# A streaming-encoder layer on eight cores: split float32r products replaced by plain float32 ones

### What does this kernel compute?

```
mod = silu(c) @ ada_w + ada_b;  shift, scale, gate = split(mod, 3)
h = rms_norm(x, g_norm) * (1 + scale) + shift
proj = h @ w_in                      # D_IN = 4880 columns
qa, ka, va, ga, qb, kb, vb, gb, za, zm = split_columns(proj)
ya = sliding_window_attention(qa, ka, va, sinks) * silu(ga)      # chunks of 64, window 128
log_alpha = log_sigmoid(za @ w_alpha + b_alpha) / 16             # rank 16
ob = gla_chunk_causal(qb, kb, vb, log_alpha)                     # state carried over all earlier tokens
yb = rms_norm(ob, g_head) * silu(gb)
merged = sigmoid(zm_a) * (ya @ w_br_a) + sigmoid(zm_b) * (yb @ w_br_b)
out = rms_norm(x + gate * (merged @ w_out), final_norm_g)
```

### What does the change do?

No operand is split any more: each of those products is one plain float32 matmul. The high and low tiles, their producers and their semaphores go. In the freed memory the weight ring has 16 tiles, the ring of x columns 6, that of keys 4 pairs. The first two blocks' keys are added chunk by chunk in turn as key weights come; the squares of the first six column blocks are added by VectorE ahead of one small matmul; the keys run a pair of blocks further ahead of the outer products; the gate of the modulation is loaded and summed in the scan, not among the later products.

```
-XT_RING, XR_RING = 4, 8
+XT_RING, XR_RING, KZ_RING = 6, 8, 4
-RING = 8
+RING = 16
...
+GATE_TILES = ((0, 1, 2, 3), (4, 5, 6, 7))
...
+BY_COLUMN = (4, 2)
...
             def quarter(q):
-                if q < RING:
+                if q < RING // 2:
                     sp.wait_ge(shift_summed, KB)
-                    if q == 3:
-                        sp.wait_ge(g_done, XR_RING)
-                    if q == RING - 1:
-                        sp.wait_ge(c_late_ready, 1)
+                elif q < RING:
+                    sp.wait_ge(gate_summed, KB)
                 else:
                     sp.wait_ge(*used_up(q - RING))
...
-            def three(o, a_hi, a_lo, b_hi, b_lo, start, stop):
-
-                mm(o, a_hi, b_hi, start=start, stop=False)
-                mm(o, a_hi, b_lo, start=False, stop=False)
-                return mm(o, a_lo, b_hi, start=False, stop=stop)
...
+            def keys_first():
+
+                for k in range(KB):
+                    pe.wait_ge(wkz_ready, k + 1)
+                    for s in range(2):
+                        if k == 0:
+                            pe.wait_ge(xt_loaded[s], 16)
+                        last = mm(key_bank(s)[:, :KZ], cols_of(s)[:, k * P:(k + 1) * P], wkz[:, k, :], start=k == 0, stop=k == KB - 1)
+                        if k == KB - 1:
+                            last.then_inc(acc_full, 1)
...
             def keys(s):
...
-                pe.wait_ge(xt_ready, s + 1)
+                pe.wait_ge(xt_loaded[s % XT_RING], 16 * (s // XT_RING + 1))
                 for k in range(KB):
-                    if s == 0:
-                        pe.wait_ge(wkz_ready, k + 1)
-                    last = three(key_bank(s)[:, :KZ], cols_high_of(s)[:, k, :], cols_low_of(s)[:, k, :],
-                                 wkz_hi[:, k, :], wkz_lo[:, k, :], k == 0, k == KB - 1)
+                    last = mm(key_bank(s)[:, :KZ], cols_of(s)[:, k * P:(k + 1) * P], wkz[:, k, :], start=k == 0, stop=k == KB - 1)
                 last.then_inc(acc_full, 1)
...
             def column_sums(s):
 
-                pe.wait_ge(cols_squared, s + 1)
-                for k in range(KB):
-                    last = mm(c_acc[:, s:s + 1], xr_raw[:, 4 + s % 2, k * P:(k + 1) * P], ones[:, 0:1], start=k == 0, stop=k == KB - 1)
-                last.then_inc(cols_summed, 1)
+                pe.wait_ge(cols_added, s + 1)
+                if s == BY_COLUMN[0]:
+                    pe.wait_ge(rs_ready, 1)
+                mm(c_acc[:, s:s + 1], col_squares[:, s % 2, 0:P], ones[:, 0:1], start=True, stop=True).then_inc(cols_summed, 1)
...
-                for part in parts:
-                    mm(c_acc[:], later_r[:], part, start=p == 0 and part is hi, stop=False, skip_group_check=True)
-                    last = mm(c_acc[:, 256:512], all_r[:], part[:, 0], start=False, stop=part is lo, skip_group_check=True)
-                last.then_inc(c_full, 1)
+                mm(c_acc[:], later, part, start=p == 0, stop=False, skip_group_check=True)
+                mm(c_acc[:, 256:512], sixteenth[:], part[:, 0], start=False, stop=True, skip_group_check=True).then_inc(c_full, 1)
...
-                        pe.wait_ge(w_ready, q + 1)
-                    last = step(acc[f % 2], k, w_hi[:, q % RING, k % 2, :], w_lo[:, q % RING, k % 2, :], k == ks[0], k == ks[-1])
+                        pe.wait_ge(w_loaded[q % RING], 16 * (q // RING + 1))
+                    last = step(acc[f % 2], k, w[:, q % RING, k % 2, :], k == ks[0], k == ks[-1])
...
             def scan_step(p, first, second):
 
                 first()
-                za_transpose(p - 1)
+                if p <= OWN:
+                    decay_sums(p - 1)
+                    za_transpose(p)
                 outer(2 * p - 4)
-                decay_logits(p - 1)
+                if p <= OWN:
+                    decay_logits(p)
                 second()
                 outer(2 * p - 3)
-                if p <= OWN:
-                    decay_sums(p - 1)
...
-            for p in range(5, PAIRS):
-                scan_step(p, lambda: keys(2 * p), lambda: keys(2 * p + 1))
-            scan_step(PAIRS, lambda: own_fill("qa", 0), lambda: own_fill("qa", 1))
-            own_fill("qa", 2)
-            own_fill("qa", 3)
+            for p in range(4, OWN):
+                scan_step(p, lambda: keys(2 * p + 2), lambda: keys(2 * p + 3))
+            scan_step(OWN, lambda: own_fill("qa", 0), lambda: own_fill("qa", 1))
+            scan_step(PAIRS, lambda: own_fill("qa", 2), lambda: own_fill("qa", 3))
             own_fill("k", 0)
...
+            def add_squares(s):
+
+                dve.wait_ge(cols_squared, s + 1)
+                sq = col_squares[:, s % 2, :]
+                link(V.tensor_tensor(sq[:, 0:512], sq[:, 0:512], sq[:, 512:1024], ALU.add))
+                link(V.tensor_tensor(sq[:, 0:256], sq[:, 0:256], sq[:, 256:512], ALU.add))
+                V.tensor_tensor(sq[:, 0:128], sq[:, 0:128], sq[:, 128:256], ALU.add).then_inc(cols_added, 1)
...
-            def w_low(q):
-                dve.wait_ge(w_hi_ready, q + 1)
-                r = q % RING
-                V.tensor_tensor(w_lo[:, r], w_raw[:, r], w_hi[:, r].bitcast(F32), ALU.subtract).then_inc(w_ready, 1)
...
+                for name in names_:
+                    dve.wait_ge(frees(name), freed(name))
+                V.tensor_tensor(m[:, n, :], tmp[:, b, :NT], tmp2[:, b * NT:(b + 1) * NT], ALU.add).then_inc(m_ready, 1)
```

More of the change, by code:

```diff
@@ L73 @@
 ORDER += [("out", n) for n in range(len(PIECES))]
-SQUARE_ORDER = [4, 5, *range(PREFIX, BLOCKS), *range(KEY_LEAD, PREFIX)]
-RMS_FIRST = 4
-RMS_ORDER = [2, OWN, *range(KEY_LEAD // 2, OWN)]
+BY_COLUMN = (4, 2)
+SUMMED_BY_COLUMN = sum(BY_COLUMN)
+RMS_ORDER = [3, OWN, 4, 5, 6]
+SQUARE_ORDER = [2 * p + i for p in RMS_ORDER for i in range(2)]
 BLOCK_ORDER = [*range(PREFIX - 1, -1, -1), *range(BLOCKS - 1, PREFIX - 1, -1)]
@@ L284, in build @@
     S = {n: sem(n) for n in names}
[L285 to L297, removed]
@@ L298, in build @@
     acc_free = [sem(f"acc_free{i}") for i in range(2)]
-    scale_loaded = [sem(f"scale_loaded{i}") for i in range(len(ADA_TILES))]
-    shift_loaded = [sem(f"shift_loaded{i}") for i in range(len(ADA_TILES))]
-    gate_loaded = [sem(f"gate_loaded{i}") for i in range(2)]
+    scale_loaded = [sem(f"scale_loaded{i}") for i in range(len(SCALE_TILES))]
+    shift_loaded = [sem(f"shift_loaded{i}") for i in range(len(SHIFT_TILES))]
+    gate_loaded = [sem(f"gate_loaded{i}") for i in range(len(GATE_TILES))]
@@ L314, in logits, with cols_of @@
         return g_acc[0] if p == 1 else z
-    def in_ring(ring, more, s):
-        r = s % XR_RING
-        return more[:, r - XR_RING + XR_MORE, :] if r >= XR_RING - XR_MORE else ring[:, r, :]
     def rows_of(s):
-        return own_rows[:, s - PREFIX, :] if s >= PREFIX else in_ring(xr_raw, xr_raw_more, s)
+        return own_rows[:, s - PREFIX, :] if s >= PREFIX else xr[:, s % XR_RING, :]
     def kd_of(p):
         return (kd, kd_odd)[p % 2]
[L329 to L339, removed]
+    def cols_of(s):
+        return xt[:, s % XT_RING, :]
     def rows_landed(s):
@@ L449, in _ @@
             sp.dma_start(wkz_raw[:], wkz_in).then_inc(wkz_loaded, 16)
-            ada(ada_scale, 1, scale_loaded, 2)
             cols(0)
-            ada(ada_scale, 1, scale_loaded, 3)
-            ada(ada_scale, 1, scale_loaded, 4)
+            scale(2)
             cols(1)
-            ada(ada_shift, 0, shift_loaded, 0)
+            scale(3)
+            scale(4)
             cols(2)
+            shift_part(0)
+            cols(3)
+            shift_part(1)
+            cols(4)
+            shift_part(2)
@@ L457, in _ @@
+            cols(5)
+            shift_part(3)
+            shift_part(4)
             sp.dma_start(sink8, sinks.partition_broadcast(P)).then_inc(consts_loaded, 16)
-            for at, n in zip(LOW_RANK_AT, (RANK + 1, RANK, RANK + 1)):
-                sp.dma_start(w_al_raw[at:at + n, :], w_alpha[0:n, :]).then_inc(consts_loaded, 16)
+            sp.dma_start(w_al[:], w_alpha).then_inc(consts_loaded, 16)
             sp.dma_start(tables[:, TABLES_FIRST:], tables_in[:, TABLES_FIRST:]).then_inc(consts_loaded, 16)
-            ada(ada_shift, 0, shift_loaded, 1)
@@ L462, in _ @@
-            cols(3)
-            ada(ada_shift, 0, shift_loaded, 2)
-            ada(ada_shift, 0, shift_loaded, 3)
-            ada(ada_shift, 0, shift_loaded, 4)
-            cols(4)
-            cols(5)
+            cols(6)
+            rows(6)
+            rows(7)
+            cols(7)
+            rows(0)
+            rows(1)
+            cols(8)
+            for s in (*range(PREFIX, BLOCKS), 2, 3):
+                rows(s)
+            cols(9)
             rows(4)
             rows(5)
-            cols(6)
@@ L471, in _ @@
-            rows(0)
-            cols(7)
-            rows(1)
-            for s in (*range(PREFIX, BLOCKS), 2, 3, 6, 7):
-                rows(s)
-            cols(8)
-            cols(9)
```

(284 more changed lines are left out.)

518 lines of the change are left out of this document (152 added, 366 removed).

### What does the profiler show before the change?

The page is one execution under the profiler, slowest core; times in us unless marked ns, Lnnn a source line. Parts: engine busy times, 40 slices in busy tenths (PEclk is TensorE's granted clock), DMA queues, the critical chain, the costliest instruction groups (busy, mean ns, idle before and its releaser), DMA issues.

```text
span 365.7 us, 5224 instructions; the slowest of 8 cores (355.5 to 365.7 us)
## 1 busy us (share of the span) xinstructions
PE 313.8 (86%) x2022; PEld 265.2 (73%) x2022; DVE 220.6 (60%) x463; ACT 170.5 (47%) x315; POOL 27.6 (8%) x29
## 2 busy tenths in 40 slices
PE   4039995989986979999699989899996979999992
PEld 3039995945753757667699878788995969999791
DVE  1687784563465678456157577628775661755845
ACT  2336318674374652546342846525624244643512
POOL 0000000000000000000000111100000000268121
PEclk9998999999998999999969999999998799999998
DMA  7999749985451480000424280067056869654303
GB/s 188 304 346 343 257 94 289 339 299 186 146 172 60 135 323 3 0 3 0 178 111 153 79 344 2 0 232 228 3 143 262 234 232 335 235 227 125 110 0 115
DMA packets 17276, 62.48 MB, mean 171 GB/s; under 512 B 1970, under 2 KB 2148, under 8 KB 16996
## 3 DMA queue, kind: packets, MB, share of 16 engines
q1 hardware_dynamic: 16692, 60.58, 48.8%
q10 hardware_dynamic: 560, 1.57, 1.4%
HBM read 61.10 MB, written 1.05 MB: 170 GB/s over the span
## 4 chain that ended last, share of the span: by engine, by line
PE 50%; DVE 17%; DMA 13%; ACT 12%; issue 3%; POOL 2%; SPq 1%; DVEq 0%; ACTq 0%; POOLq 0%
PE bank L550 11%; PE bank L551 11%; PE bank L552 11%; PE bank L658 10%; DMA w_raw<-in_w_panels 6%; DMA ada_scale<-in_ada_t 5%; DVE w_lo L1155 5%; ACT tmp L1494 2%; ACT w_hi L1517 2%; DMA xr_raw<-in_x_rows 2%; PE bank L587 1%; DVE xt_lo L1020 1%; DVE ada_scale L976 1%; DMA gate_b_tile<-in_ada_t 1%; POOL m_lo L529 1%
## 5 line engine op out<-in xcount | busy, mean ns | idle before, releaser
L1155 DVE TENSOR_TENSOR w_lo<-w_raw,w_hi 128x1024 fp32r<-128x1024 f32 x52 | 62.3, 1221 | 38.9 <-ACT w_hi L1517 38.5
L550 PE MATMUL bank<-h_hi,w_hi 128*128 128x256 f32 (+1 forms) x192 | 58.8, 306 | 6.1 <-DVE w_lo L1155 4.4
L1517 ACT ACTIVATE w_hi<-w_raw 128x1024 fp32r<-128x1024 f32 x52 | 53.3, 1052 | 21.8 <-DMA w_raw<-in_w_panels 21.7
L551 PE MATMUL bank<-h_lo,w_hi 128*128 128x256 f32 (+1 forms) x192 | 56.7, 296 | 0.0
L552 PE MATMUL bank<-h_hi,w_lo 128*128 128x256 f32 (+1 forms) x192 | 56.6, 295 | 0.0
L550 PE MATMUL bank<-wkz_hi,xt_hi 128*128 128x272 f32 x96 | 31.2, 325 | 18.4 <-DVE xt_lo L1020 18.3
L550 PEld LDWEIGHTS bank<-h_hi,w_hi 128*128 128x128 f32 x192 | 38.7, 202 | 7.7 <-DVE w_lo L1155 5.2
L551 PEld LDWEIGHTS bank<-h_lo,w_hi 128*128 128x128 f32 x192 | 38.8, 202 | 0.3 <-issue 0.2
L552 PEld LDWEIGHTS bank<-h_hi,w_lo 128*128 128x128 f32 x192 | 38.6, 201 | 0.0
L550 PEld LDWEIGHTS bank<-wkz_hi,xt_hi 128*128 128x128 f32 x96 | 20.2, 210 | 20.1 <-DVE xt_lo L1020 16.1
L658 PE MATMUL bank<-xr_raw,kd 128*128 128x512 f32 x64 | 28.7, 593 | 2.1 <-DVE kd L1126 2.1
(11 more groups left out here) (250 smaller groups left out, 678.1 us busy)
## 6 DMA issues: line engine op xcount, KB each, us to landing
w_raw<-in_w_panels SPq DMA_DIRECT2D x52, 512.0 KB, 6.1
xt_raw<-in_x_cols SPq DMA_DIRECT2D x12, 512.0 KB, 12.2
xr_raw<-in_x_rows SPq DMA_DIRECT2D x12, 512.0 KB, 6.1
ada_shift<-in_ada_t SPq DMA_DIRECT2D x3, 1024.0 KB, 13.4
ada_scale<-in_ada_t SPq DMA_DIRECT2D x2, 1024.0 KB, 13.8
xt_raw_more<-in_x_cols SPq DMA_DIRECT2D x4, 512.0 KB, 7.0
gate_a_tile<-in_ada_t SPq DMA_DIRECT2D x4, 512.0 KB, 5.3
gate_b_tile<-in_ada_t SPq DMA_DIRECT2D x4, 512.0 KB, 6.3
```

Source lines behind the costliest of these rows:

```text
L550: mm(o, a_hi, b_hi, start=start, stop=False)
L551: mm(o, a_hi, b_lo, start=False, stop=False)
L1155: V.tensor_tensor(w_lo[:, r], w_raw[:, r], w_hi[:, r].bitcast(F32), ALU.subtract).then_inc(w_ready, 1)
L1517: A(w_hi[:, q % RING], w_raw[:, q % RING], ACT.Copy).then_inc(w_hi_ready, 1)
```

### What were the times without the change?

| what | value |
|---|---|
| median of 3 runs | 369.37 us (369.26 to 394.94) |
| the profiled execution's own time | 367.54 us |
| its span on the slowest core (core 3) | 365.7 us (all cores 355.5 to 365.7) |
| TensorE busy, matmul / weight load | 313.8 us (86%) / 265.2 us (73%) |
| VectorE busy | 220.6 us (60%), 62.3 of it the low halves of the weight tiles |
| ScalarE busy | 170.5 us (47%), 53.3 of it the high halves of the weight tiles |
| DMA | 62.48 MB, mean 171 GB/s |
| mean granted TensorE clock, core 3 | 0.963 |

### What did the forecast say?

TensorE was taken to bound the kernel almost everywhere (busy 313.8 of 365.7 us). About +51 us of added matmul work and about -29 us of removed waits were netted as +21: forecast 390 us, range 380 to 401 us.

### Faster or slower?

Change in run time: +6.0%.

The kernel now takes 391.19 us against 369.31 us before in the same job: a ratio of 1.060 (95% interval 1.054 to 1.067), 22 us slower. In some executions the cores of one die, or of both, show a lower granted clock and take some per cent longer; comparisons here are between executions without that and, for the kernel with tiles loaded only 8 ahead, which had none, between the cores of the die that kept its clock.

The account below looks back on a forecast made before the run.

Parts of the forecast that it names:

- The price of the matmuls: Key and own products on TensorE: plain float32 costs 0.43 us against 0.36 per 256 columns, 0.86 against 0.68 per 512.
- The small matmuls: Decay sums and logits lose their split, about 14 us more; column sums in one matmul instead of eight save 5.5 us.
- What came back: Waits for splits on TensorE's path, at the start and later, and the merge: together about -29 us.
- 18 from splits, lead and ring: Some 24 us of smaller later waits (low halves, decays), of which longer lead and ring of 16 may return 18.
- 2 from the merge: The merge before the last product was claimed to give 2 us more.
- The start: TensorE waits 15.1 us before the first key product, of which the loads allow perhaps 8 us back.
- The ring of 16: Sixteen weight tiles, with the longer lead, may return 18 of some 24 us of smaller later waits.
- The rival: TensorE's key stage paced by ScalarE and VectorE chains; the pair of lead frees another 25 us, about 365 us; faster 0.04.

### Why was the prediction right, and where its account was not?

**The main cause.** The kernel is slower because one plain float32 product takes TensorE longer than the three float32r products that it replaces, and TensorE sets the end. With the old order, the splits and the ring of 8 all kept, plain products alone took the kernel from 369.5 to 394.6 us, as slow as the whole change (391.2 us). With the new order kept and three float32r matmuls of the same shape put back for each key and own product, it took 351.4 us.

**The price of the matmuls: right.** The prediction took the price from plain products that the kernel already had: outer products of 512 columns at 0.86 us, against 0.68 for three split ones, and from these 0.43 us against 0.36 for 256 columns. After the change a product of 256 columns took 0.43 us (3.46 us for eight). Its sum was 34 us for the own products and 10 for the keys. With three float32r matmuls put back for the own products alone the changed kernel took 357.4 us, 34 us less, and with them put back for the keys too 351.4 us, 6 less again. By the ratios to the kernel before, which took 369.3 us in one job and 366.7 in the other, these are 31 and 6 us, so the 44 us were 37 to 40. Behind the scan the fit is closest: 224 products of 256 columns and 72 of 512 are 28.6 us by the prediction's prices, and that stage took 184.1 us with plain products and 155.7 with three float32r matmuls, 28.4 less. The Trainium skill, "FP8 and Floating Point Precision", section TensorE Precision Notes, says that true float32 takes "4 passes through PE array". The traces agree: 3.46 us for 8 x 256 columns are 1.69 ns a column, about four columns' time at 2.4 GHz.

**Why not 4 to 3.** Four passes against three would be a third more. The step grew by a fifth, from 0.36 to 0.43 us, because each of the split matmuls of 256 columns took 0.12 us and not the 0.107 of 256 columns at 2.4 GHz, while the plain ones, at 0.43 against four times 0.107, were within 2% of it. A count of passes alone would have given an estimate of 61 us more for the same 146,432 columns (one pass more of each at 2.4 GHz), not 44.

**The small matmuls: right.** The decay sums and logits lost their split as well, which the prediction priced at 14 us, against 5.5 saved by column sums in one matmul. In the timelines, a late pair's sums went from 1.2 us to 2.4, and an outer product with the logits behind it from 3.7 to 4.6, first before and then after (from start to start):

```profile
141.94 0.49 PE L633 MATMUL bank<-earlier,all_r 33*128 33x512 f32 x1
...
143.16 0.29 PE L550 MATMUL bank<-wkz_hi,xt_hi 128*128 128x272 f32 x1
...
146.40 3.60 PE L658 MATMUL bank<-xr_raw,kd_odd 128*128 128x512 f32 x8
149.44 0.80 PE L616 MATMUL bank<-w_al,zaT 81*128 81x256 f32 x2
150.08 0.29 PE L550 MATMUL bank<-wkz_hi,xt_hi_more 128*128 128x272 f32 x1
```
```profile
104.50 1.12 PE L517 MATMUL bank<-earlier,sixteenth 1*128 1x512 f32 x2
...
106.94 0.38 PE L496 MATMUL bank<-tables,kz 128*16 128x128 f32 x2
107.16 3.60 PE L539 MATMUL bank<-xr,kd 128*128 128x512 f32 x8
110.69 1.12 PE L502 MATMUL bank<-w_al,zaT 17*128 17x256 f32 x4
111.74 3.93 PE L462 MATMUL bank<-wkz,xt 128*128 128x272 f32 x16
```

That is 2.1 us a pair, at most 15 over seven pairs, where 14 were forecast. The column sums went from 1.7 us a block to about 0.1, some 6 us back over four blocks. So the small matmuls cost some 8 us, all of them in the scan.

**What came back: the size nearly fits, the account does not.** The prediction listed its returns as 8 us at the start, 18 from splits, lead and ring, and 2 from the merge. That is 28 and not the 29 that it names, and with the 51 added it would be +23, not the +21 of the forecast. With three float32r matmuls put back, the new kernel has the large matmul work of the old one and was 15 to 18 us faster (351.4 us beside 366.7 in its job, 369.3 in the first); it carried some 8 us more of small matmuls, so 23 to 26 us did come back. That the forecast came out within 1 us is in part luck: 4 to 7 us too much for the large matmuls stand against 2 to 5 too many returned and 2 lost in the addition.

The returns were put down to the missing splits, the lead and the ring. Behind the scan the splits' part is not a gain of removing them. Once the large products are plain, the old kernel hides its splits by itself: from ScalarE's copy of branch B's queries, which ends the scan, to the end, TensorE's waits fell from 8.6 to 0.6 us with all splits still made, and that stage took 184.9 us with the splits and 184.1 without. In the scan something was left to gain. The old kernel with plain products ended it at 205.6 us, and the changed kernel at 206.0 in spite of its 8 us more of small matmuls; over the whole span TensorE's waits were 44.4 us in the kernel before, 32.3 with plain products alone, and 22.0 after the change. How much of these last 8 to 10 us is the missing splits and how much the new order, no run separates. So the same waits can be counted once, either as hidden by longer matmuls or as removed with the splits. The 2 us of the merge are not shown: the kernel before has only 0.2 us of TensorE waits around its last merge (from 325 to 345 us).

**The start: mis-sized.** The prediction expected 8 us from the 15.1 us wait before the first key product. It came to 4.4 us: two blocks' keys were done at 36.2 us before and at 31.7 us after. The first line of each pair below is the first key product, the last is the matmul behind the two blocks' keys:

```profile
23.90 0.59 PE L550 MATMUL bank<-wkz_hi,xt_hi 128*128 128x272 f32 x1 [15.14 <-DVE xt_lo L1020]
...
36.17 1.84 PE L587 MATMUL bank<-ones,xr_raw 128*128 128x1 f32 x16
```
```profile
17.43 1.25 PE L448 MATMUL bank<-wkz,xt 128*128 128x272 f32 x2 [9.95 <-DMA xt<-in_x_cols]
21.79 10.11 PE L448 MATMUL bank<-wkz,xt 128*128 128x272 f32 x30 [3.11 <-DMA xt<-in_x_cols]
31.74 0.50 PE L479 MATMUL bank<-ones,col_squares 128*128 128x1 f32 x4
```

The first product starts 6.5 us earlier, but the next then waits for the second block's columns of x to land, and the keys behind it began at a lower clock (0.80 granted from 20 to 40 us, 0.91 before), so less than the 8 us came back. The ring of 16 was expected to help as well: with loads held to 8 tiles ahead, cores 4 to 7 took 386.3 to 388.9 us, where the changed kernel's eight cores took 384.9 to 390.1.

**The rival.** The strongest way to the other side was that the scan was paced by chains through ScalarE and VectorE that the records hide, so that a pair of lead would free 25 us more. The scan, up to the queries of branch B, took 197.75 us before, 205.96 after, and 194.44 with three float32r matmuls in the new order. So the new order without splits ended it 3 us earlier with some 8 us more of small matmuls in it: it freed some 11 us and not 25.

### What carries over to other kernels?

Price a change of matmul form by the distance of starts of matmuls of that form that the kernel already runs, then multiply by its own columns; the ratio of passes alone overstates it where the short matmuls don't stream at full rate. Waits for helper engines beside a bound engine are not additive with its work: a longer matmul hides them, and where it has hidden them, as behind the scan here, taking the helpers' work away gained next to nothing (184.9 against 184.1 us), so both savings must not be entered in one sum. The fast form here would be three float32r matmuls with the splits taken off the path: with no split work at all and the small matmuls plain, this order took 351.4 us. How much of the split work could be hidden there, no run shows.

### What did the runs show of the hardware?

Float32r matmuls of 256 columns at a granted clock of 1.00 start 0.12 us apart; after an idle stretch of 3.48 us in the kernel before they start 0.21 us apart until 287.3 us, which is 256 columns at 1.2 GHz. The timeline of the kernel before around that wait (start, length, instruction, idle time before it):

```profile
282.13 0.69 PE L807 MATMUL bank<-tables,yb 128*128 128x128 f32 x2 [3.48 <-DVE y_lo L1285]
...
283.25 0.41 PE L550 MATMUL bank<-h_hi,w_hi 128*128 128x256 f32 x1
283.47 0.41 PE L551 MATMUL bank<-h_lo,w_hi 128*128 128x256 f32 x1
...
287.51 0.28 PE L552 MATMUL bank<-h_hi,w_lo 128*128 128x256 f32 x1
287.63 0.38 PE L807 MATMUL bank<-tables,yb 128*128 128x128 f32 x2
```

So that wait cost more than its length: 24 matmuls, nearly all at the lower level, took some 2 us more than at the higher one (5.2 us from 282.47, against 24 x 0.12). The Trainium skill, "TensorE: Matmul & The Clock Gate", section What's actually happening, names these two levels, 1.2 and 2.4 GHz, in its table of the two states; the distances of starts here show both. With no wait as long as that behind the start, the changed kernel's granted clock from 206 us on was 0.99, against 0.97 in the kernel before from 198 us on. With plain products alone, in the old order and with all splits, it was 0.99 there too, so it came with the plain products: one way in which they gave back a part of their price.
